# Stage boundaries of a 13-stage transformer kernel: transposed x scaled and split one 128-column tile at a time, in another order with the squares and the weight splits

**Trace summary.** How to read it: one execution, slowest core, us unless ns; L and a number is a source line. 1 busy time by engine, 2 the same in 40 slices (tenths; PEclk the granted TensorE clock), 3 DMA queues, 4 the chain that set the end, 5 groups by cost and what they waited for, 6 DMA issues and landing times.

```text
span 2188.9 us, 25877 instructions
## 1 busy us (share of the span) xinstructions
PE 2109.9 (96%) x10461; PEld 1756.2 (80%) x10461; DVE 1202.4 (55%) x1456; ACT 1013.3 (46%) x1275; POOL 68.1 (3%) x100
## 2 busy tenths in 40 slices
PE   8998999999999999999999999999999999998999
PEld 6887987888888776788888879878877787787887
DVE  5445686554645564555465556564555455765444
ACT  6344435444544454553354443353455444764342
POOL 1000000000000000000000000070000000000000
PEclk9999999999999999999999999999999999979999
DMA  8553435555555351455555644675646755214553
GB/s 261 194 173 118 153 97 172 195 201 195 201 173 184 131 167 54 132 196 197 192 173 173 200 147 156 193 223 191 173 134 153 214 175 174 79 39 136 191 173 116
DMA packets 265379, 361.02 MB, mean 165 GB/s; under 512 B 19855, under 2 KB 206651, under 8 KB 265132
## 3 DMA queue, kind: packets, MB, share of 16 engines
q1 hardware_dynamic: 256800, 351.57, 49.0%
q10 hardware_dynamic: 7772, 7.17, 1.8%
q0 software_dynamic: 688, 0.62, 0.1%
HBM read 357.75 MB, written 1.57 MB: 164 GB/s over the span
## 4 chain that ended last, share of the span: by engine, by line
PE 88%; DVE 6%; ACT 3%; DMA 1%; issue 1%; ACTq 1%; SPq 0%; POOL 0%; DVEq 0%
PE bank L390 17%; PE bank L392 17%; PE bank L391 17%; PE acc L650 6%; PE acc L651 6%; PE acc L652 6%; PE bank L385 2%; PE bank L387 2%; PE bank L386 2%; PE tr L630 2%; PE acc L680 1%; DMA raw_in<-ffn_w_in 1%; PE acc L682 1%; PE acc L681 1%; DVE w_lo_ L414 1%
## 5 line engine op out<-in xcount | busy, mean ns | idle before, releaser
L390 PE MATMUL bank<-w_hi_,xt_hi_ 128*128 128x512 f32 x1760 | 706.7, 402 | 12.2 <-DVE h_tok L755 5.2
L414 DVE TENSOR_TENSOR w_lo_<-raw_in,w_hi_ 128x2048 fp32r<-128x2048 f32 (+1 forms) x327 | 574.8, 1767 | 235.3 <-ACT w_hi_ L404 235.0
L392 PE MATMUL bank<-w_hi_,xt_lo_ 128*128 128x512 f32 x1760 | 688.6, 391 | 0.0
L391 PE MATMUL bank<-w_lo_,xt_hi_ 128*128 128x512 f32 x1760 | 687.8, 391 | 0.0
L404 ACT ACTIVATE w_hi_<-raw_in 128x2048 fp32r<-128x2048 f32 (+1 forms) x327 | 480.1, 1484 | 85.0 <-PE bank L392 22.5
L760 DVE TENSOR_TENSOR wo_lo_<-raw_out,wo_hi_ 128x2048 fp32r<-128x2048 f32 x80 | 184.0, 2300 | 476.1 <-ACT wo_hi_ L726 476.1
L390 PEld LDWEIGHTS bank<-w_hi_,xt_hi_ 128*128 128x128 f32 x1760 | 332.2, 189 | 79.1 <-issue 6.2
L392 PEld LDWEIGHTS bank<-w_hi_,xt_lo_ 128*128 128x128 f32 x1760 | 331.5, 188 | 71.4
L391 PEld LDWEIGHTS bank<-w_lo_,xt_hi_ 128*128 128x128 f32 x1760 | 332.5, 189 | 62.5
L726 ACT ACTIVATE wo_hi_<-raw_out 128x2048 fp32r<-128x2048 f32 x80 | 153.3, 1916 | 364.2 <-PE acc L652 364.2
L650 PE MATMUL acc<-wo_hi_,ht_hi_ 128*128 128x512 f32 x576 | 224.3, 389 | 2.4 <-DVE ht_lo_ L747 2.3
(11 more groups left out here) (322 smaller groups left out, 1870.6 us busy)
## 6 DMA issues: line engine op xcount, KB each, us to landing
raw_in<-ffn_w_in SPq DMA_DIRECT2D x352, 512.0 KB, 4.8
raw_out<-ffn_w_out SPq DMA_DIRECT2D x88, 1024.0 KB, 5.0
raw_in<-hg_w_in SPq DMA_DIRECT2D x16, 1024.0 KB, 5.2
raw_in<-fox_w_in SPq DMA_DIRECT2D x16, 1024.0 KB, 5.4
raw_in<-conv_w_in SPq DMA_DIRECT2D x12, 1024.0 KB, 5.1
raw_in<-hg_w_out SPq DMA_DIRECT2D x4, 1024.0 KB, 5.0
raw_in<-fox_w_out SPq DMA_DIRECT2D x4, 1024.0 KB, 5.0
raw_in<-conv_w_out SPq DMA_DIRECT2D x4, 1024.0 KB, 5.1
```

Of the source, the lines that this page charges most:

```text
L390: mm(o, g.xt_hi_[:, k, tok], wh[:, par, k, 0:w], start=first, stop=False)
L391: mm(o, g.xt_hi_[:, k, tok], wl[:, par, k, 0:w], start=False, stop=False)
L392: last = mm(o, g.xt_lo_[:, k, tok], wh[:, par, k, 0:w], start=False, stop=end)
L414: dve.e.tensor_tensor(g.piece(g.wl, n, half, k), raw, g.piece(g.wh, n, half, k).bitcast(F32), ALU.subtract).then_inc(g.w_lo, 4 if k is Non ...
```

**Old kernel.**

- time, median of 3 (2186.98 to 2193.26): 2190.21 us
- profiled execution: 2190.24 us, span 2188.9 us
- granted TensorE clock, mean of the span: 0.989
- PE busy: 2109.9 us (96%)
- DVE busy: 1202.4 us (55%)
- ACT busy: 1013.3 us (46%)
- chain that ended last: PE 88%, DVE 6%, ACT 3%, DMA 1%

**Computes.**

```python
def rmsnorm(x, g):
    y = x * lax.rsqrt(jnp.mean(x * x, axis=-1, keepdims=True) + EPS)
    return y * g

def swiglu(h, w_in, w_out):          # w_in 1024 x 5632, w_out 2816 x 1024
    gate, up = jnp.split(h @ w_in, 2, axis=-1)
    return (jax.nn.silu(gate) * up) @ w_out

x = x + 0.5 * swiglu(rmsnorm(x, g0), w_in, w_out)
x = x + mixer(rmsnorm(x, g1))
x = x + 0.5 * swiglu(rmsnorm(x, g2), w_in, w_out)
```

**Change tried.** The SBUF copy of the scaled transposed x and its semaphore go. The transposes of both token tiles go to four banks (two of them accumulators of the stage before) and the second tile's no longer wait. ScalarE takes one 128x128 tile from PSUM, times the gain, as the high part; VectorE computes PSUM times gain minus high in one operation. That makes 16 small operations on each engine where there were 4 (and 4 more on VectorE). The product waits k by k. Three stages (hgrn, conv, kv) go through k with both token tiles of each; the others go through token tile 0, then 1. In DIAG stages both norms come ahead of all copies; in FFN stages the squares of tile 1 come between the pieces of tile 0 and of tile 1, and the early Sqrt that loaded the table ahead of time is gone. Chunk 1's first half of weights: behind an FFN, ScalarE splits it in front of the squares (in DIAG stages behind the copies), VectorE at the end of the turn; its second half in four pieces behind the silu of token tile 0. In an FFN that doesn't follow an FFN (and in the first), all eight pieces come behind the silu of token tile 0.

```diff
+BY_K = (S_HGRN, S_CONV, S_KV)
+def turn_order(s):
+    if s in BY_K:
+        return [(t, k) for k in range(KT) for t in range(NT)]
+    return [(t, k) for t in range(NT) for k in range(KT)]
+def pieces_for(u, t, k, feature_major, both):
+    if both:
+        return 8 * (k // 4) + 8
+    if u not in U:
+        return 8 * t + 4 * (k // 4) + 4
+    if U.index(u) in BY_K:
+        return 2 * k + (2 if feature_major else t + 1)
+    return 8 * (1 if feature_major else t) + k + 1
...
 def pe_product(g, pe, n, t, out, u, w=CW, feature_major=False, slot=None, both=False):
-    def operands(half):
-        pe.wait_ge(g.w_lo, 8 * n + 4 * half + 4)
...
+    def operands(k):
+        pe.wait_ge(g.w_lo, 8 * n + 4 * (k // 4) + 4)
+        pe.wait_ge(g.xt_lo, 16 * u + pieces_for(u, t, k, feature_major, both))
...
 def elementwise_chunk(g, q, split, n, read, slot=None, by_tile=False, between=None):
     for t in range(2):
-        if not by_tile:
+        if not by_tile and (t or n not in N0):
             split(g, q, n + 1, t)
...
+def first_ffn_chunk(g, q, split, s, read, slot=None):
+    n = N0[s]
+    by_ffn = s > 0 and STAGES[s - 1] == "ffn"
+    for t in range(2):
+        for k in range(KT):
+            if slot:
+                slot(t * KT + k)
+            if t and not by_ffn:
+                split(g, q, n + 1, k // 4, k % 4)
+            elif t and k % 2:
+                split(g, q, n + 1, 1, k // 2)
+        read(t)
+def x_turned(g, s, t, k):
+    a = 2 if s == S_FFN[7] else 0
+    bank = (g.tr[0], g.tr[1], g.accs[a], g.accs[a + 1])[2 * t + k % 2]
+    return bank[:, k // 2 * P:(k // 2 + 1) * P]
 def pe_turn_x(g, pe, s):
     for t in range(NT):
         for half in range(2):
-            if t:
-                pe.wait_ge(g.scaled, 4 * s + half + 1)
             pe_wait_x(g, pe, s, t, half)
...
 def act_turn_x(g, act, s, first=None):
+    u, n0 = U[s], N0[s]
+    by_ffn = s > 0 and STAGES[s - 1] == "ffn"
+    if s in DIAG:
+        act.step(act.e.activation(g.sums[:, 0, 4:5], g.ident[:, 0:1], ACT.Sqrt))
+        for t in range(NT):
+            act_squares(g, act, s, t)
+            act_root(g, act, s, t)
+    else:
+        if by_ffn:
+            act_split(g, act, n0 + 1, 0)
         act_squares(g, act, s, 0)
+    act.wait_ge(g.prod, 2 * n0)
+    for t, k in turn_order(s):
+        if s not in DIAG and (t, k) == (1, 0):
             act_squares(g, act, s, 1)
+        act.wait_ge(g.turned, 4 * turned_before(u) + 2 * t + 2)
+        if k >= 2:
+            act.wait_ge(g.xt_lo, 16 * u + turn_order(s).index((t, k - 2)) + 1)
+        act.e.activation(g.xt_hi_[:, k, t * P:(t + 1) * P], x_turned(g, s, t, k), ACT.Copy,
+                         scale=g.gains[:, GAIN[s] + k:GAIN[s] + k + 1]).then_inc(g.xt_hi, 1)
+        if first and (t, k) == (0, KT - 1):
             first()
+    if s in DIAG:
+        act_split(g, act, n0 + 1, 0)
+    else:
         for t in range(NT):
             act_root(g, act, s, t)
...
+def dve_turn_x(g, dve, s, first=None):
     u = U[s]
     if s in DIAG:
+        for t in range(NT):
+            dve_ms(g, dve, s, t)
+            dve.wait_ge(g.rstd, 2 * s + t + 1)
+            dve.e.tensor_scalar(g.diag_[:, t, :], g.ident[:], g.rstd_[:, t:t + 1], None, ALU.mult).then_inc(g.diag, 1)
+    for i, (t, k) in enumerate(turn_order(s)):
+        dve.wait_ge(g.xt_hi, 16 * u + i + 1)
+        place = g.xt_hi_[:, k, t * P:(t + 1) * P].bitcast(F32)
+        dve.e.scalar_tensor_tensor(g.xt_lo_[:, k, t * P:(t + 1) * P], x_turned(g, s, t, k),
+                                   g.gains[:, GAIN[s] + k:GAIN[s] + k + 1], place, ALU.mult,
+                                   ALU.subtract).then_inc(g.xt_lo, 1)
+        if first and (t, k) == (0, KT - 1):
             first()
     if s not in DIAG:
         for t in range(NT):
             dve_ms(g, dve, s, t)
+    if s > 0 and STAGES[s - 1] == "ffn":
+        dve_split(g, dve, N0[s] + 1, 0)
```

More of the change, by code:

```diff
@@ L65 @@
 DIAG = {S_HGRN: 0, S_FOX: 1, S_CONV: 2, S_KV: 3, S_NSA: 4}
+GAIN = {**dict(zip(S_FFN, FFN_GAIN)), S_HGRN: G_NORM + 8, S_FOX: G_NORM + 32, S_CONV: G_MIX, S_KV: G_KV,
+        S_NSA: G_MIX + 8}
+BY_K = (S_HGRN, S_CONV, S_KV)
 M_FOX, M_NSA = 3 * NCH, 7 * NCH + 1
@@ L84 @@
 w_hi w_lo prod wo_hi wo_lo second acc narrow_mm
-turned scaled xt_hi xt_lo squares ms root rstd diag x_new
+turned xt_hi xt_lo squares ms root rstd diag x_new
 first_gains other_turned other_gains lb_e lower_bound
@@ L379, in pe_product @@
                 slot(t * KT + k)
-            if f == 0 and k % 4 == 0:
-                operands(k // 4)
+            if f == 0:
+                operands(k)
             first, end = k == 0, k == KT - 1
@@ L455, in act_wait_x @@
         act.wait_ge(g.x_new, 4 * X[before] + 2 * half + t + 1)
+def x_turned(g, s, t, k):
+    a = 2 if s == S_FFN[7] else 0
+    bank = (g.tr[0], g.tr[1], g.accs[a], g.accs[a + 1])[2 * t + k % 2]
+    return bank[:, k // 2 * P:(k // 2 + 1) * P]
 def pe_turn_x(g, pe, s):
-    u = U[s]
     for t in range(NT):
         for half in range(2):
-            if t:
-                pe.wait_ge(g.scaled, 4 * s + half + 1)
             pe_wait_x(g, pe, s, t, half)
@@ L469, in pe_turn_x @@
                 pe.wait_ge(g.first_gains, 2)
-            for k in range(4):
-                o = g.tr[half][:, k * P:(k + 1) * P]
+            for k in range(4 * half, 4 * half + 4):
                 if s in DIAG:
-                    ins = pe.e.matmul(o, x_tile(g, t, 4 * half + k), g.diag_[:, t, :], start=True, stop=True)
+                    ins = pe.e.matmul(x_turned(g, s, t, k), x_tile(g, t, k), g.diag_[:, t, :], start=True, stop=True)
                 else:
-                    ins = pe.e.transpose(o, x_tile(g, t, 4 * half + k), g.ident[:])
+                    ins = pe.e.transpose(x_turned(g, s, t, k), x_tile(g, t, k), g.ident[:])
             ins.then_inc(g.turned, 1)
@@ L494, in act_turn_x @@
 def act_turn_x(g, act, s, first=None):
[L495 to L498, removed]
-        act_squares(g, act, s, 0)
[L500 to L504, removed]
-            act_squares(g, act, s, 1)
[L506 to L512, removed]
+    u, n0 = U[s], N0[s]
[8 more added lines that the diff above has]
+            act_split(g, act, n0 + 1, 0)
+        act_squares(g, act, s, 0)
+    act.wait_ge(g.prod, 2 * n0)
+    for t, k in turn_order(s):
+        if s not in DIAG and (t, k) == (1, 0):
+            act_squares(g, act, s, 1)
+        act.wait_ge(g.turned, 4 * turned_before(u) + 2 * t + 2)
[4 more added lines that the diff above has]
+        if first and (t, k) == (0, KT - 1):
             first()
-    if deferred:
+    if s in DIAG:
+        act_split(g, act, n0 + 1, 0)
+    else:
         for t in range(NT):
@@ L523, in dve_ms @@
     dve.e.reciprocal(g.rstd_[:, t:t + 1], g.sums[:, t, 3:4]).then_inc(g.rstd, 1)
-def dve_turn_x(g, dve, s, gain, first=None):
+def dve_turn_x(g, dve, s, first=None):
     u = U[s]
[L529 to L532, removed]
     if s in DIAG:
[L535 to L552, removed]
+        for t in range(NT):
[9 more added lines that the diff above has]
+        if first and (t, k) == (0, KT - 1):
             first()
@@ L563, in pe_turn_o @@
             if t:
-                pe.wait_ge(g.xt_lo, 4 * u + half + 1)
+                pe.wait_ge(g.xt_lo, 16 * u + 4 * half + 4)
             pe.wait_ge(*ready(t))
@@ L576, in act_turn_o @@
             act.e.activation(g.xt_hi_[:, 4 * half:4 * half + 4, t * P:(t + 1) * P],
-                             g.tr[half][:].rearrange("p (k n) -> p k n", k=4), ACT.Copy).then_inc(g.xt_hi, 1)
+                             g.tr[half][:].rearrange("p (k n) -> p k n", k=4), ACT.Copy).then_inc(g.xt_hi, 4)
 def dve_turn_o(g, dve, u):
@@ L582, in dve_turn_o @@
         for half in range(2):
-            dve.wait_ge(g.xt_hi, 4 * u + 2 * t + half + 1)
+            dve.wait_ge(g.xt_hi, 16 * u + 8 * t + 4 * half + 4)
             place = slice(4 * half, 4 * half + 4), slice(t * P, (t + 1) * P)
             dve.e.tensor_tensor(g.xt_lo_[:, place[0], place[1]], g.tr[half][:].rearrange("p (k n) -> p k n", k=4),
-                                g.xt_hi_[:, place[0], place[1]].bitcast(F32), ALU.subtract).then_inc(g.xt_lo, 1)
+                                g.xt_hi_[:, place[0], place[1]].bitcast(F32), ALU.subtract).then_inc(g.xt_lo, 4)
 def pe_out(g, pe, s, u, n, both=False):
@@ L726, in act_ffn @@
             act.e.activation(g.oh[:], g.raw_out[:], ACT.Copy).then_inc(g.wo_hi, 2)
+        if c == 0:
+            first_ffn_chunk(g, act, act_split, s, read, slot)
+            continue
         slot_c = (lambda j: slot(2 * KT * c + j)) if slot and c < chunks else None
-        elementwise_chunk(g, act, act_split, n0 + c, read, slot_c, by_tile=bool(slot_c),
-                          between=(lambda: turn(c - 1)) if c else None)
+        elementwise_chunk(g, act, act_split, n0 + c, read, slot_c, by_tile=bool(slot_c), between=lambda: turn(c - 1))
     c = NCH - 1
@@ L742, in dve_ffn @@
     n0 = N0[s]
```

(39 more changed lines are left out.)

**Forecast.** TensorE, busy 96% of the span, was taken as the bound, with only idle time at thirteen stage starts to win. Gains of -12.9 and losses of +14.5 us made about +2 us: 2192 us, between 2180 and 2202 us.

**After the run.** The kernel now needs 0.72% more time.

The changed kernel takes 2206.82 us (median of 4, 2205.59 to 2208.36), the kernel before beside it 2189.64 us: a ratio of 1.0072, 95% interval 1.0057 to 1.0086. It is slower by about 17 us, above the range of the forecast. The profiled execution spans 2205.2 us at a mean granted clock of 0.986 (before: 2188.9 us, 0.989).

What follows compares the result with a forecast made beforehand.

Steps and rivals of the forecast that it cites:

- gains of 12.9 us: Earlier first products: -3.6 us in two attention mixers, -8.8 us in eight FFNs, -0.5 us in hgrn, conv and kv.
- losses of 14.5 us: Second weight chunk: +12.3 us from stalls in six FFNs, +2.2 us from late h in two FFNs behind an FFN.
- best case: FFN stages: silu comes in time, as pieces run fast and table loads hide in waits; stalls vanish, gains stay, 2178 us.
- TensorE's first products come sooner: Stage starts: about 1.8 us sooner in each of two attention mixers, about 1.1 us sooner in each of eight FFNs.
- the second chunk's weights would stall TensorE in FFNs behind a mixer: Three FFNs: weight pieces behind a late silu are ready at 13.8 us, wanted at 11.2 us, a 2.6 us stall.
- What a stall costs: FFNs that don't follow an FFN: 2.6 us in three, about 1.5 us in three with slots, +12.3 us in all.
- The three FFNs with extra work in slots: FFNs with extra work in slots: a stall of about 1.5 us each, from weight pieces behind the late silu.
- The two FFNs behind an FFN: FFNs that follow an FFN: the late h costs some 0.8 and 1.4 us, +2.2 us together.
- The sparse attention: One of two attention mixers: tile 1's transposes no longer wait for a late diag, first product about 1.8 us sooner.
- hgrn, conv and kv: Their products start sooner but go at VectorE's pace, 0.35 to 0.4 us a piece; -0.5 us in all.
- The place of the weight pieces: FFNs not behind an FFN: all eight second-chunk pieces come only behind silu of token tile 0; +12.3 us of stalls.

**Why the prediction was wrong.**

The main cause of the measured outcome: in the eight FFN stages the new turn of x (sixteen 128x128 pieces handed from ScalarE to VectorE, with squares between them and the Sqrt table load in line) brings ScalarE to the silu of the first chunk late, and the second chunk's weights and h behind it. With the old turn put back in those stages alone, and everything else as changed, the kernel took 2193.96 us beside 2193.86 of the kernel before (ratio 0.9998), where the changed kernel stands at 1.0072. That is some 16 us, the whole difference; what the other parts of the change give and take about cancels. The sixteen pieces alone don't make the kernel slower by more than the error. With them kept and three smaller parts undone together (the early Sqrt, the place of the weight pieces in the FFNs that don't follow an FFN, a weight split of the sparse attention), the kernel took 2195.67 us, ratio 1.0006 (0.9992 to 1.0020). How much of the loss each part of the turn makes stays open. In the FFN behind HGRN the last root (ScalarE's square root for the row norms, which the silu needs) ends 8.6 us behind the first product where it was 4.0. Of the difference 1.28 us is the table load; made ahead of time again, it brought the silu of that stage 0.8 us sooner.

The forecast was about 2192 us: gains of 12.9 us and losses of 14.5 us. (Its best case, all gains and no losses, was given as 2178 us; its own terms make 2177.) Its steps, one by one:

- **That TensorE's first products come sooner** was right, and well sized. Forecast were 3.6 us in the two attentions and 8.8 us in the eight FFNs; the traces show 3.7 and 8.5 us.
- **That the second chunk's weights would stall TensorE in FFNs behind a mixer** was right in its mechanism and its times. Forecast: silu 10 us behind the first product, the first four pieces at 13.8, wanted at 11.2, a stall of 2.6 us. Measured in the FFN behind HGRN: silu at 9.9, TensorE going on at 13.6 after a stall of 2.4 us.
- **What a stall costs** was mis-sized: the sum took the idle time alone. Behind the 2.38 us stall TensorE ran at a granted clock of 0.59 over the next 3.6 us and fitted 10 matmuls where 18 went before, another 1.5 us. The three FFNs behind a mixer were priced at 7.8 us and lost 12.7. That the drop doesn't always follow is seen in a profile of the changed kernel with only a weight split of the sparse attention put back: nearly the same stall (2.39 us), then clock 1.00.
- **The three FFNs with extra work in slots** (small jobs for later stages, put between the matmuls) were priced at 4.5 us by a guess that the slots give slack, and lost 10.5. In the first FFN TensorE waits 3.9 us for low parts of weights, in three places. In the FFN behind the convolution ScalarE itself issues the load of a table that TensorE needs, behind the roots (at 1424.01 us). TensorE waits 4.0 us for it where it waited 0.3 before, and the granted clock is 0.54 over the 7 us that follow, where it was 1.00. In the FFN behind the kv stage TensorE waits 4.0 us for another late result of ScalarE where it waited 1.3 before; a later wait of 2.3 us falls to 0.2, so that this stage lost 1.5 us only. The forecast applied ScalarE's lateness to the weights and to h, and not to all else that ScalarE does behind the roots.
- **The two FFNs behind an FFN** were priced at 2.2 us and lost 1.8: right.
- **The sparse attention** was counted as a gain of 1.8 us and lost 3.8 in the profile. The prediction looked at its head and not at the weight split that now stands in front of a 128x1 gain vector, for which ScalarE sits idle 2.54 us. With that split put back the idle time fell to 0.53 us and the kernel took 2202.27 us, ratio 1.0051. That is about 4.6 us less, no more than the error of such a difference, so the size stays open.
- **hgrn, conv and kv** were expected to gain 0.5 us, as VectorE would need 0.35 to 0.4 us a piece. They gained 2.8 us. The forecast took the duration of one operation for the pace of a row of them; successive ones overlap. In the order of these three stages four banks take turns, neither engine waits for the other, and a piece goes every 0.26 us on VectorE (ScalarE at 1622.03, 1622.28, 1622.53 and VectorE at 1622.20, 1622.45 in the timeline of the kv stage of the changed kernel):

```profile
1622.03 0.38 ACT L553 ACTIVATE xt_hi_<-tr,gains 128x128 fp32r<-128x128 f32 x1
1622.17 0.36 PE L405 MATMUL bank<-xt_hi_,w_hi_ 128*128 128x256 f32 x1 [0.93 <-DVE xt_lo_ L581]
1622.20 0.34 DVE L581 SCALAR_TENSOR_TENSOR xt_lo_<-acc,gains,xt_hi_ 128x128 fp32r<-128x128 f32 x1
1622.28 0.39 ACT L553 ACTIVATE xt_hi_<-acc,gains 128x128 fp32r<-128x128 f32 x1
1622.45 0.34 DVE L581 SCALAR_TENSOR_TENSOR xt_lo_<-tr,gains,xt_hi_ 128x128 fp32r<-128x128 f32 x1
1622.53 0.39 ACT L553 ACTIVATE xt_hi_<-tr,gains 128x128 fp32r<-128x128 f32 x1
```

- **The place of the weight pieces**, named as what stood against the gains, is not a cause by itself: the kernel before with the late pieces alone took 2196.01 us, ratio 1.0010 (0.9997 to 1.0024). With the late silu of the new turn it does cost: undone in the changed kernel it gave some 6 us back, and the early Sqrt alone some 8 us, each within 4 to 5 us.

So only the sparse attention went the other way than forecast. Counted as the forecast counts them, the gains of 12.9 us came out at 15.0, and the losses of 14.5 us at 31.2. What failed is the size of the losses, and the range ended at 2202 us, below the 2206.8 measured.

**What to carry to other kernels.**

An earlier start of the bottleneck engine is worth only what the helpers can follow: beside the time of the first product, work out when the engine that feeds the second chunk comes free, and apply a delay to everything in its queue (weights, loads that it issues, results for other stages). Small handed-over pieces save latency at the head and cost throughput behind it; with two banks they went at 0.39 us each, with four at 0.26. Before a stall is priced, look in the trace at the clock behind stalls of that length.

**What was not expected of the hardware.**

- In the FFN behind HGRN the same code with nearly the same stall (2.38 and 2.39 us) was followed by a granted clock of 0.59 in one execution and of 1.00 in another, over the same 3.6 us.
- A stage whose code had not changed moved by +6.5 us between two profiles (the sparse attention, in the kernel before with only the weight pieces of other stages moved). Much of it runs at the lower clock by turns: the granted clock between 1856 and 2000 us was 0.88 on average in the one profile and 0.82 in the other. Only the timed runs tell such differences.
- Late in the convolution stage TensorE waits for the low parts of its second product's operand. In the two kernels with the old order of that stage (the kernel before, and the one with the late weight pieces alone) the wait was 2.20 us and the granted clock over the next 4 us 1.00. In all six kernels with the new order it was 2.29 us, and the clock 0.57 to 0.66, which cost that stage some 1.6 us in the changed kernel. What decides this isn't known; the length of the wait alone doesn't, as the case of 2.39 us and clock 1.00 shows.
- A table load cost no more than its own 1.28 us: the last root ended at 378.82 us, the load began at 378.84 and the silu at 380.14. The Trainium skill (ScalarE: Activation LUTs, "What ACT_TABLE_LOAD costs") gives 1.28 us for the load and about as much again for a drain; the trace agrees with the first and shows no second.
